# Two projections of a 64-row tile in the two column halves of the array, and sample attention merged over heads

## The diff under test

For the last tile alone, one function computes both u and gv after unit 5. It takes the 64 real columns of the stationary tile, writes u to partitions 0 to 63 of bank 4 and gv to partitions 64 to 127 of bank 5, and alternates between the two; the u and gv matmuls of stages 5 and 6 fall away there. ScalarE and VectorE read 64 partitions of these banks for that tile. In the sample attention, heads that share a key group and are multiplied by the same stationary tile go into one matmul: two heads in the scores (8 moving columns instead of 4) and four heads in the product with the cached values (16 instead of 4).

```diff
@@ -500,6 +500,18 @@
                 e.wait_ge(S["v_gv"], gt - 1)
             project(5, "kv", 256, "pe_kv")
 
+        def u_gv_proj(gt):
+
+            e.wait_ge(S["v_ropeR"], gt + 1)
+            e.wait_ge(S["a_vaug"], gt + 1)
+            for kc in range(KC):
+                for a, name in ((0, "u"), (1, "gv")):
+                    o = Z_OFF[name]
+                    i = e.matmul(ps[64 * a:64 * a + 64, 4 + a, :], lhsT=hTm[:, kc, 0:64], rhs=w_in(kc, o, o + 512),
+                                 start=(kc == 0), stop=(kc == KC - 1))
+                    if kc == KC - 1:
+                        i.then_inc(S[("pe_uz", "pe_gv")[a]], 1)
+
         def u_proj(gt):
             e.wait_ge(S["v_ropeR"], gt + 1)
             project(4, "u", 512, "pe_uz")
@@ -556,10 +568,12 @@
                 e.wait_ge(S["d_ldk"], 16)
                 e.wait_ge(S["v_x2"], gt - 1)
             for b in range(8 * part, 8 * part + 8):
-                for h in range(8):
-                    par, hq = h % 2, h // 2
-                    e.matmul(ps[:, 6 + par, hq * 64 + b:hq * 64 + 64:16], lhsT=kTc[par * 64:par * 64 + 64, b, h // 4, :],
-                             rhs=qT[par * 64:par * 64 + 64, hq, b:64:16], start=True, stop=True, skip_group_check=True)
+                for g in range(2):
+                    for par in range(2):
+                        s4 = ps[:, 6 + par, 0:256].rearrange("p (h q) -> p h q", h=4)
+                        e.matmul(s4[:, 2 * g:2 * g + 2, b:64:16], lhsT=kTc[par * 64:par * 64 + 64, b, g, :],
+                                 rhs=qT[par * 64:par * 64 + 64, 2 * g:2 * g + 2, b:64:16], start=True, stop=True,
+                                 skip_group_check=True)
             if part == 0:
                 return
             for h in range(8):
@@ -580,10 +594,12 @@
                          rhs=PT[0:64, 2 + h % 2, (h // 2) * 64:(h // 2 + 1) * 64], start=(h == 0), stop=False,
                          skip_group_check=True)
             for b in range(8 * part, 8 * part + 8):
-                for h in range(8):
-                    i = e.matmul(ps[0:65, 4, h * 64 + b:h * 64 + 64:16], lhsT=vaugc[:, b, h // 4, :],
-                                 rhs=PT[:, h % 2, (h // 2) * 64 + b:(h // 2) * 64 + 64:16], start=False,
-                                 stop=(b == 15 and h == 7), skip_group_check=True)
+                for g in range(2):
+                    o5 = ps[0:65, 4, :].rearrange("p (h u q) -> p u h q", h=4, u=2)
+                    p5 = PT[:, 0:2, 0:256].rearrange("p u (h q) -> p u h q", h=4)
+                    i = e.matmul(o5[:, :, 2 * g:2 * g + 2, b:64:16], lhsT=vaugc[:, b, g, :],
+                                 rhs=p5[:, :, 2 * g:2 * g + 2, b:64:16], start=False,
+                                 stop=(b == 15 and g == 1), skip_group_check=True)
             if part == 1:
                 i.then_inc(S["pe_spv"], 1)
 
@@ -649,13 +665,15 @@
                 kv_proj(gt)
             elif st == 5:
                 qk_transpose(gt)
-                if gt > 0:
+                if gt == LAST:
+                    u_gv_proj(gt)
+                elif gt > 0:
                     u_proj(gt)
             elif gt == 0:
                 return
             elif st == 2:
                 q_proj(gt)
-            elif st == 6:
+            elif st == 6 and gt < LAST:
                 gv_proj(gt)
             elif st == 15 + late(gt):
                 c_transpose(gt)
@@ -812,11 +830,13 @@
             e.wait_ge(S["v_kdup"], gt + 1)
             if gt >= 16:
                 e.wait_ge(S["v_kro"], gt - 15)
-            e.activation(out=gl_u, in_=bank(4), func=AF.Square, scale=GELU_SQ).then_inc(S["a_squ"], 1)
+            n = 64 if gt == LAST else P
+            e.activation(out=gl_u[0:n], in_=ps[0:n, 4, :], func=AF.Square, scale=GELU_SQ).then_inc(S["a_squ"], 1)
 
         def gv_square(gt):
             e.wait_ge(S["pe_gv"], gt)
-            e.activation(out=gl_gv, in_=bank(5), func=AF.Square, scale=GELU_SQ).then_inc(S["a_sqgv"], 1)
+            n = 64 if gt == LAST else P
+            e.activation(out=gl_gv[0:n], in_=ps[P - n:P, 5, :], func=AF.Square, scale=GELU_SQ).then_inc(S["a_sqgv"], 1)
 
         def u_tanh(gt):
             e.wait_ge(S["v_inu"], gt)
@@ -1099,26 +1119,30 @@
 
         def u_inner(gt):
             e.wait_ge(S["a_squ"], gt)
-            e.scalar_tensor_tensor(out=gl_u, in0=gl_u, scalar=1.0, in1=bank(4), op0=ALU.add,
+            n = 64 if gt == LAST else P
+            e.scalar_tensor_tensor(out=gl_u[0:n], in0=gl_u[0:n], scalar=1.0, in1=ps[0:n, 4, :], op0=ALU.add,
                                    op1=ALU.mult).then_inc(S["v_inu"], 1)
...
         def gv_out(gt):
             e.wait_ge(S["a_thgv"], gt)
             if gt == LAST:
                 e.wait_ge(S["d_og"], 16)
-            e.scalar_tensor_tensor(out=gv_s, in0=gl_gv, scalar=1.0, in1=bank(5), op0=ALU.add,
+            n = 64 if gt == LAST else P
+            e.scalar_tensor_tensor(out=gv_s[0:n], in0=gl_gv[0:n], scalar=1.0, in1=ps[P - n:P, 5, :], op0=ALU.add,
                                    op1=ALU.mult).then_inc(S["v_gv"], 1)
...
```

More of the change, by code:

```diff
@@ L1108, in u_out @@
                 e.wait_ge(S["d_scr"], 32 * CACHE_PARTS)
-            e.scalar_tensor_tensor(out=u_s, in0=gl_u, scalar=1.0, in1=bank(4), op0=ALU.add,
+            n = 64 if gt == LAST else P
+            e.scalar_tensor_tensor(out=u_s[0:n], in0=gl_u[0:n], scalar=1.0, in1=ps[0:n, 4, :], op0=ALU.add,
                                    op1=ALU.mult).then_inc(S["v_u"], 1)
@@ L1113, in gv_inner @@
             e.wait_ge(S["a_sqgv"], gt)
-            e.scalar_tensor_tensor(out=gl_gv, in0=gl_gv, scalar=1.0, in1=bank(5), op0=ALU.add,
+            n = 64 if gt == LAST else P
+            e.scalar_tensor_tensor(out=gl_gv[0:n], in0=gl_gv[0:n], scalar=1.0, in1=ps[P - n:P, 5, :], op0=ALU.add,
                                    op1=ALU.mult).then_inc(S["v_ingv"], 1)
```

## The program it belongs to

```python
x = x + 0.5 * swiglu_1(rmsnorm(x))                  # width 1024, hidden 2816
z = rmsnorm(x) @ w_in                               # q 512 | k 128 | v 128 | u 512 | gv 512
# sample requests: 8 heads of 64 in 2 key groups, window 128, learned sink per head
k_all = concatenate([cache_k_win, k], axis=1)       # 128 cached positions + 4 new ones
v_all = concatenate([cache_v_win, v], axis=1)
ya = sink_attend(q, k_all, v_all, valid, sinks)     # softmax(q k / 8) v
u, gv = gelu(u), rmsnorm(gelu(gv))
yg = u * (tril(W_s) @ gv + b_s)                     # chunks of up to 128 positions
x = x + concatenate([rmsnorm(ya), rmsnorm(yg)]) @ w_out
x = x + 0.5 * swiglu_2(rmsnorm(x))
y = rmsnorm(x)
```

## Baseline

| what | value |
|---|---|
| time, median of 3 (lowest to highest) | 1262.55 us (1261.33 to 1263.23) |
| the profiled execution's own time | 1263.02 us |
| its span on the slowest core (all cores: 1255.1 to 1261.5) | 1261.5 us |
| TensorE busy | 1224.6 us, 97% |
| VectorE busy | 688.7 us, 55% |
| ScalarE busy | 371.7 us, 29% |
| chain of waits that ended last | PE 93%, DMA 2%, DVE 2%, issue 2% |
| mean granted TensorE clock | 0.997 |

### One profiled run, no edit

How to read it: one execution, slowest core, us unless ns; L and a number is a source line. 1 busy time by engine, 2 the same in 40 slices (tenths; PEclk the granted TensorE clock), 3 DMA queues, 4 the chain that set the end, 5 groups by cost and what they waited for, 6 DMA issues and landing times.

```text
span 1261.5 us, 24341 instructions; the slowest of 8 cores (1255.1 to 1261.5 us)
## 1 busy us (share of the span) xinstructions
PE 1224.6 (97%) x8268; PEld 706.0 (56%) x8268; DVE 688.7 (55%) x1290; ACT 371.7 (29%) x748; POOL 274.7 (22%) x395
## 2 busy tenths in 40 slices
PE   5899999999999999999999999999999999999997
PEld 2556544666545555665565466555555556565663
DVE  2744433444444456667556566785665665743444
ACT  3311200111202233444144344434433433220112
POOL 1111000100111223333133233332323221311012
PEclk9999999999999999999999999999999999999999
DMA  9166725555478923243889346459412364384462
GB/s 242 42 142 136 145 52 132 116 128 137 97 124 222 233 76 66 71 114 52 212 185 196 81 82 138 76 109 233 125 51 42 77 153 81 66 213 113 102 110 100
DMA packets 50590, 153.76 MB, mean 122 GB/s; under 512 B 6216, under 2 KB 9672, under 8 KB 50312
## 3 DMA queue, kind: packets, MB, share of 16 engines
q0 software_dynamic: 29664, 92.29, 39.8%
q1 hardware_dynamic: 17928, 58.57, 13.2%
q10 hardware_dynamic: 2880, 1.36, 0.4%
HBM read 190.92 MB, written 34.61 MB: 179 GB/s over the span
## 4 chain that ended last, share of the span: by engine, by line
PE 93%; DMA 2%; DVE 2%; issue 2%; ACT 0%; DVEq 0%; POOL 0%; ACTq 0%; POOLq 0%
PE ps L428 49%; PE ps L459 24%; PE ps L482 8%; PE ps L636 4%; PE ps L415 1%; DMA gus<-keep 1%; PE ps L534 1%; PE ps L439 1%; DMA gfms<-gfm 1%; PE ps L643 1%; PE ps L476 1%; PE ps L622 1%; PE ps L546 1%; DMA gus<-wgu 1%; PE ps L520 0%
## 5 line engine op out<-in xcount | busy, mean ns | idle before, releaser
L428 PE MATMUL ps<-hT,gus 128*128 128x384 bf16 (+1 forms) x3520 | 559.1, 316 | 7.8 <-DVE th L1015 3.1
L428 PEld LDWEIGHTS ps<-hT,gus 128*128 128x128 bf16 x3520 | 341.4, 98 | 203.0 <-issue 13.5
L763 ACT ACTIVATE th<-ps 128x384 f32<-128x384 f32 (+1 forms) x264 | 125.0, 473 | 533.7 <-PE ps L428 532.4
L1015 DVE SCALAR_TENSOR_TENSOR th<-th,ps 128x384 f32<-128x384 f32 (+1 forms) x264 | 139.9, 530 | 245.4 <-ACT th L763 245.0
L459 PE MATMUL ps<-wds,hid 128*128 128x512 bf16 x1188 | 267.1, 379 | 1.1 <-DVE xres L1044 1.1
L459 PEld LDWEIGHTS ps<-wds,hid 128*128 128x128 bf16 x1188 | 114.2, 98 | 132.4 <-issue 2.9
L1356 POOL TENSOR_TENSOR stat<-stat,mhalf 128x1 f32<-128x1 f32 x121 | 82.2, 681 | 441.3 <-DVE stat L971 426.6
L1044 DVE SCALAR_TENSOR_TENSOR xres<-ps,xres 128x512 f32<-128x512 f32 x132 | 91.1, 690 | 140.9 <-PE ps L459 140.8
L1024 DVE TENSOR_TENSOR hid<-ps,th 128x384 bf16<-128x384 f32 (+1 forms) x220 | 116.7, 531 | 31.7 <-PE ps L428 19.7
L428 PE MATMUL ps<-wreg,gus 128*128 128x384 bf16 x704 | 118.2, 326 | 3.3 <-DVE wreg L992 3.3
L482 PE MATMUL ps<-wreg,hTm 128*128 128x512 bf16 (+1 forms) x552 | 115.2, 351 | 0.0
(11 more groups left out here) (118 smaller groups left out, 794.5 us busy)
## 6 DMA issues: line engine op xcount, KB each, us to landing
gus<-wgu POOLq DMA_DIRECT2D x70, 512.0 KB, 6.5
wds<-wd POOLq DMA_DIRECT2D x60, 384.0 KB, 7.1
gus<-keep POOLq DMA_DIRECT2D x40, 512.0 KB, 4.6
keep<-gus SPq DMA_DIRECT2D x29, 512.0 KB, 5.1
xres<-xin SPq DMA_DIRECT2D x18, 512.0 KB, 13.7
yout<-xres SPq DMA_DIRECT2D x17, 512.0 KB, 3.1
aside<-xres SPq DMA_DIRECT2D x12, 512.0 KB, 6.5
xres<-aside SPq DMA_DIRECT2D x12, 512.0 KB, 10.8
```

Source lines behind the costliest of these rows:

```text
L428: i = e.matmul(ps[:, b, 0:w], lhsT=gus[q % 3][:, half + kc * 128: half + (kc + 1) * 128], rhs=hT_cols(st, st + w)[:, kc, :], start=(kc == ...
L763: e.activation(out=th[n % 2][:, 0:w], in_=ps[:, RING_NO["g", n] % 3, 0:w], func=AF.Tanh, scale=0.5).then_inc(S["a_th"], 1)
L1015: e.scalar_tensor_tensor(out=t, in0=t, scalar=1.0, in1=ps[:, RING_NO["g", n] % 3, 0:w], op0=ALU.add, op1=ALU.mult).then_inc(S["v_gs"], 1)
```

## A guess before measuring

TensorE was taken to set the pace, its matmul groups standing back to back. Savings of 1.6 + 0.9 + 3.3 = 5.8 us, less up to 0.5 us given back, led to 1257.0 us, range 1255.2 to 1260.3 us.

## Measured

Run time stayed within half a per cent, down by 0.47%.

The changed kernel takes 1256.6 us (median of 6 executions) beside 1262.62 us for the kernel before, measured together. The ratio is 0.9953, with a 95% interval of 0.9938 to 0.9967: about 5.9 us less, 0.47%. Ratios and averages over executions leave out those in which the cores of one die ran at a lower granted clock (one of the six of each kernel here). The profiled execution took 1257.42 us with a span of 1255.9 us on its slowest core; VectorE (689.2 us) and ScalarE (371.7 us) are as busy as before.

What follows compares the result with a forecast made beforehand.

Steps and rivals of the forecast that it cites:

- Projections (forecast 1.6 us): Last tile's u and gv: 16 matmuls alternating between column halves, priced by the 1.85 us output projection, replace 3.46 us.
- Scores (forecast 0.9 us): Scores against the cache: 128 matmuls in 1.88 us become 64 at the same 15 ns pace, saving about 0.9 us.
- loading the stationary tile sets this pace: In the scores, 8 moving columns instead of 4 should keep the 15 ns pace, as stationary loading should set it.
- Cached values (forecast 3.3 us): Products with cached values: 128 matmuls in 4.38 us become 32 of 34 ns, 1.1 us; 16 columns should not lengthen one.
- The feared price of 250 ns: Strided 16-column reads make merged value products 250 ns each, 8.0 us in all; time near 1266 us; slower at 0.03.
- Up to 0.5 us given back by VectorE: VectorE has one gap of 1.73 us less to catch up in, so up to 0.5 us of the saving returns.

## Review

### Why the prediction was right, and what its sum left out

**The main cause.** About 5.65 us of TensorE work left a stretch in which TensorE had no pause and set the pace: 3.20 us from the products with the cached values, 1.61 us from the projections and 0.84 us from the scores. 0.40 us came back, so that 5.25 us are gone on nearly every core: the stretch from the last tile's q and k transposes to the transposes ahead of its output projection fell from 49.32 to 44.07 us. The time fell by 5.9 us (ratio 0.9953, interval 0.9938 to 0.9967). The forecast of 1257.0 us stands beside 1256.6 us. That they agree so closely is partly chance: the interval of the ratio leaves room for 4.2 to 7.8 us, and the work that was priced gave 5.25 us; what the rest of the 5.9 us may be follows under the clock.

**Projections (forecast 1.6 us): right.** The forecast took the price from a group in the same form in the same trace, the last tile's output projection, 1.85 us for 16 matmuls. The merged group took 1.85 us. With gv moved into the same column half as u, and nothing else changed, it took 3.57 us, so the two halves at once are the cause. The Trainium skill, "TensorEngine Tiling (Array Packing)", Key Properties, states that different tiles of the array can load and multiply in parallel; the trace agrees, with 1.85 beside 3.57 us.

**Scores (forecast 0.9 us): right.** 64 matmuls of 8 columns took 1.04 us, 16 ns each; 128 of 4 columns had taken 1.88 us, 15 ns each. The saving was 0.84 us. That loading the stationary tile sets this pace, as the forecast assumed, was not tested.

**Cached values (forecast 3.3 us): right, 3.20 us.** The forecast said that the number of matmuls sets the time and not their columns. 512 moving columns in all took 4.38 us as 128 matmuls and 1.18 us as 32, so the time went with the number: 34 and 37 ns each, and inside the rows the starts are 34 ns apart in both. The feared price of 250 ns for strided reads of 16 columns did not appear. The Trainium skill, "TensorEngine Tiling (Array Packing)", Instruction Overhead, states that a matmul with 1 moving column has the same latency as one with 60, and the trace agrees in that 4 and 16 columns cost nearly the same. With the merged attention alone the stretch was 45.24 us on all cores, 4.08 us less, which is the sum of scores and values.

**Up to 0.5 us given back by VectorE: right, 0.33 us for the wait.** The two feed-forward units behind the merged projections follow each other without the gv projection between, and VectorE begins `cT` of tile 16, the transposed input of that tile's output projection, 1.36 us into the next unit instead of 0.36 us. The output projection of tile 16 then starts 3.38 us after its transposes instead of 3.05 us. With the attention alone merged this wait was absent, and with both projections in one column half it was 0.07 us. Some 0.1 us more, which the sum had not, came back at the start of the merged projections: they begin 0.43 us after the q and k transposes instead of 0.34 us, in one column half too.

**What the sum left out: the clock.** The forecast priced each group at the durations of one profile, in which the granted clock stayed at 1.00 through the stretch. Profiled again, the unchanged kernel showed 0.50 (1.2 GHz) on 4 of 8 cores, in the feed-forward unit behind the first group of products with the cached values, 64 matmuls of one head each. That unit took 4.26 us instead of 2.62 us and the stretch 51.0 us. With the projections merged and the values left at one matmul per head, 6 of 8 cores fell; with projections and scores merged and the values left so, 4 of 8. In the four profiles with merged values (32 cores) none fell in this stretch. So the change also takes away a loss of 1.7 us that the kernel before has on some cores. (Near 430 us the clock also falls on 0 to 2 cores of a profile, with and without the change; on core 1 of the first profile TensorE had just waited for a transfer there. That is not tied to the change.)

This bears on the difference between 5.25 us in the stretch and 5.9 us in the span averaged over cores; 0.65 us would be a fall on two cores in five. In the pair of profiles without such falls the averaged spans differ by 5.0 us, in the pair with 4 cores fallen before the change by 6.1 us. But with the attention alone merged the averaged span fell by 4.29 us, beside 4.08 us in the stretch, which would be a fall on one core in eight. The share in the executions that were only timed was not measured, so this reading of the 0.65 us fits and is not shown.

It also accounts for what two partial changes gained. The merged projections alone, 1.17 us shorter in the stretch where the clock held, moved the time by a ratio of 0.9993 (0.9982 to 1.0004), an interval that still holds 1.17 us. The full change with the values put back, 2.0 us shorter where it held, moved it by 0.9995 (0.9985 to 1.0005). The granted clock averaged over cores and executions was 0.9964 and 0.9962 for them, and 0.9968 for the kernel before beside them. A fall of 1.7 us is worth 0.0013 of it, so by estimate the clock fell on three and on four in ten more of their cores than in the kernel before, and took back 0.5 and 0.75 us. Their averaged spans were 0.70 and 1.21 us shorter, which is close to what this leaves of 1.17 and 2.0 us.

**What stays open.** Why the clock falls on one core and not on the next in the same execution, with the same instructions at the same places, was not found.

### What to carry to other kernels

Where a trace already holds a group in the form that a change will give to another, its duration is the best price there is: here it was right to the hundredth of a microsecond. Many small matmuls that share a stationary tile should become one with more moving columns: here, up to 16 columns, the number of matmuls and not of columns set the time. One profile of 8 cores can miss a loss that half the cores have in the next one: where small matmuls stand in a row, look at the granted clock of every core, and at a second profile before a small difference is explained.

### What the runs showed of the hardware that was not expected

- The granted clock fell to 0.50 (1.2 GHz) while TensorE was busy without a gap, behind 72 small matmuls (8 of 64 columns and 64 of 4). In the four profiles of kernels that multiply the cached values one head at a time it did so on 0 and 4 (kernel before), 6 (projections merged) and 4 (projections and scores merged) of 8 cores, and cost about 1.7 us each time. With 16 matmuls of 16 columns in place of the 64 it did so on none of 32 cores.
- Matmuls of 4 or 8 moving columns that alternate between the two row halves pass at 15 to 16 ns each (the two of a pair start 4 ns apart, and a pair follows every 27 ns), while the full-height ones with 65 stationary columns pass at 34 to 37 ns.
- Two column halves with 64 stationary columns each gave 1.85 us for 16 matmuls of 512 columns where one half took 3.57 us, a factor of 1.93.
